# Order of the low parts, joint products, sums of squares, first up units and router in a one-core two-block kernel

**Profile.** The page is one execution under the profiler, slowest core; times in us unless marked ns, Lnnn a source line. Parts: engine busy times, 40 slices in busy tenths (PEclk is TensorE's granted clock), DMA queues, the critical chain, the costliest instruction groups (busy, mean ns, idle before and its releaser), DMA issues.

```text
span 1148.7 us, 17754 instructions
## 1 busy us (share of the span) xinstructions
PE 1099.5 (96%) x7038; PEld 803.4 (70%) x7038; DVE 648.0 (56%) x1342; ACT 395.6 (34%) x662; POOL 6.0 (1%) x21
## 2 busy tenths in 40 slices
PE   9899999999997999999999999999999999999994
PEld 5878778996897999999789995444444444443442
DVE  4899997726557899988898853222222222221213
ACT  5522326426454565556575321111111111111112
POOL 2000000000000000000000000000000000000000
PEclk9999999999999999999999989999999999999998
DMA  7444323544244666665453489999999999999993
GB/s 290 147 149 145 103 88 111 177 147 146 75 147 129 197 223 224 223 227 196 146 201 111 147 329 420 422 420 421 420 421 420 421 421 421 420 421 421 420 421 155
DMA packets 56550, 302.64 MB, mean 263 GB/s; under 512 B 6545, under 2 KB 7441, under 8 KB 31889
## 3 DMA queue, kind: packets, MB, share of 16 engines
q1 hardware_dynamic: 53712, 290.74, 66.2%
q10 hardware_dynamic: 2752, 10.72, 2.5%
HBM read 300.39 MB, written 1.05 MB: 262 GB/s over the span
## 4 chain that ended last, share of the span: by engine, by line
PE 77%; DMA 10%; DVE 9%; ACT 2%; issue 2%; SPq 0%; ACTq 0%; DVEq 0%
PE psum L1898 76%; DMA arena<-in_experts 5%; DMA sq<-in_experts 2%; DMA spare<-in_experts 2%; DVE arena L1076 2%; DVE arena L1079 2%; DVE w_low L1076 2%; ACT w_high L621 1%; PE psum L2575 0%; DVE x L1076 0%; DMA arena<-in_memT 0%; DVE h_low L1076 0%; DVE rt L1079 0%; DVE arena L1073 0%; ACT arena L857 0%
## 5 line engine op out<-in xcount | busy, mean ns | idle before, releaser
L1898 PE MATMUL psum<-arena 128*64 128x512 f32 (+5 forms) x1448 | 258.4, 450 | 8.8 <-DMA arena<-in_experts 2.6
L1898 PEld LDWEIGHTS psum<-arena 128*64 128x64 f32 (+2 forms) x1448 | 134.1, 161 | 133.9 <-issue 118.3
L1076 DVE TENSOR_TENSOR w_low<-ring,w_high 128x1024 fp32r<-128x1024 f32 x146 | 176.7, 1220 | 26.5 <-ACT w_high L621 26.2
L1898 PE MATMUL psum<-h_high,w_high 128*128 128x256 f32 x528 | 151.8, 288 | 8.3 <-DVE w_low L1076 4.8
L621 ACT CAST w_high<-ring 128x1024 fp32r<-128x1024 f32 x146 | 150.6, 1043 | 25.9 <-DMA ring<-in_stream 20.1
L1898 PE MATMUL psum<-h_low,w_high 128*128 128x256 f32 x528 | 149.0, 282 | 0.0
L1898 PE MATMUL psum<-h_high,w_low 128*128 128x256 f32 x528 | 148.9, 282 | 0.0
L1898 PE MATMUL psum<-y_high,w_high 128*128 128x256 f32 x480 | 137.2, 286 | 6.7 <-DVE y_low L1079 3.9
L1079 DVE SCALAR_TENSOR_TENSOR arena<-arena,psum 128x512 f32<-128x512 f32 (+1 forms) x44 | 29.1, 662 | 196.0 <-ACT arena L1026 188.9
L1898 PE MATMUL psum<-y_low,w_high 128*128 128x256 f32 x480 | 135.6, 282 | 0.0
L1898 PE MATMUL psum<-y_high,w_low 128*128 128x256 f32 x480 | 135.5, 282 | 0.0
(11 more groups left out here) (255 smaller groups left out, 1454.4 us busy)
## 6 DMA issues: line engine op xcount, KB each, us to landing
ring<-in_stream SPq DMA_DIRECT2D x180, 512.0 KB, 3.5
arena<-in_experts SPq DMA_DIRECT2D x88, 1024.0 KB, 26.3
parts<-in_experts SPq DMA_DIRECT2D x27, 1024.0 KB, 26.8
ring<-in_experts SPq DMA_DIRECT2D x27, 1024.0 KB, 26.5
spare<-in_experts SPq DMA_DIRECT2D x16, 1024.0 KB, 26.2
x<-in_experts SPq DMA_DIRECT2D x9, 1024.0 KB, 26.3
sq<-in_experts SPq DMA_DIRECT2D x8, 1024.0 KB, 26.5
h<-in_experts SPq DMA_DIRECT2D x8, 1024.0 KB, 26.4
```

What stands on the lines that cost most here:

```text
L1076: return dve.tensor_tensor(o, a, b, op)
L1898: return pe.matmul(o, a, b, start=start, stop=stop, skip_group_check=True)
```

**Timings so far.**

| | us |
|---|---|
| median of 3 runs | 1153.62 (1152.66 to 1155.85) |
| profiled execution, its own time | 1150.4 |
| its span | 1148.7 |
| TensorE busy in the span | 1099.5 (96%) |
| VectorE busy | 648.0 (56%) |
| ScalarE busy | 395.6 (34%) |
| chain that ended last: TensorE, DMA, VectorE | 77%, 10%, 9% |

**Task.**

```python
h = rms_norm(x, norm_mix_pre); q, k, v, u, gate_logits = split(h @ w_in)
lam_bar = exp(lam * dt)                       # per group and state, complex
_, states = associative_scan(combine, (decay, bu))      # s_t = lam_bar * s_(t-1) + bu_t
merged = gate_attn * (o_attn @ w_branch_attn) + gate_ssm * (o_ssm @ w_branch_ssm)
x = x + rms_norm(merged @ w_out, norm_mix_post)
x = x + rms_norm(memory_cross_attention(rms_norm(x), rms_norm(mem)), norm_xa_post)
up = causal_conv(rms_norm(x) @ w_up) + conv_b; gate, val = split(up)      # 2 x 2816 wide
x = x + rms_norm((gelu(gate) * val) @ w_down, norm_ffn_post)
h = x + hybrid_mixer(rms_norm_2(x)); y = h + hierarchical_moe(rms_norm_2(h)); out = rms_norm_2(y)
```

**Patch.** The low parts of the units u, q, k, v are put ahead of, or earlier within, the work on angles and the table, and ScalarE rounds all of u sooner. In each recurrence the two products with cosine and sine become one instruction of twice the size, before and behind the scan. For the two norms behind `out` and `xo`, VectorE adds the middle squares to the first, and TensorE sums four of eight tiles. The first four up units are multiplied input tile by input tile instead of one unit behind the other; the first down unit is moved between the up units of step 3, and the highs and lows around it are reordered. The router writes weights and ranks in place instead of copying them, and runs 5 instead of 12 filler matmuls.

```diff
-DOWNS = {j: [j - 2] for j in range(2, FT - 2)}
+DOWNS = {j: [j - 2] for j in range(3, FT - 2)}
+BESIDE = {3: 0}
...
-        UNITS += [("fg", i), ("fv", i)]
+        UNITS += [("fg", i)] + [("dn", BESIDE[j]) for j in (i,) if j in BESIDE] + [("fv", i)]
...
+HIGHS = {0: (UNIT_AT["fg", 3] + 1, UNIT_AT["dn", 0] + 1), 1: (UNIT_AT["dn", 1] + 1, UNIT_AT["fg", 4] + 1)}
+LOWS = {0: (("fv", 2), ("fg", 3), ("dn", 0)), 1: (("fv", 3), ("dn", 1), ("fg", 4)), 2: (None, None, None)}
+for j in range(3, FT):
+    LOWS[j] = (("fv", j + 1) if j + 1 < FT else ("dn", FT - 3), ("dn", j - 1) if j < FT - 3 else None,
+               ("fg", j + 2) if j + 2 < FT else None)
...
             operand_high(h0h, h, KT)
+            weights_high(UNIT_AT["u", 3] + 1)
...
-                weights_high(UNIT_AT[("fv", j)] + 1 + SPLIT_RING)
+                weights_high(max(UNIT_AT[("fv", j)] + 1 + SPLIT_RING, HIGHS.get(j, (0, 0))[0]))
...
+            def squares_added_between(norm):
+                for i in range(1, 3):
+                    dve.wait_ge(squares, 4 * (norm - 1) + i + 1)
+                    ins = tt_(sq[:, 0:2], sq[:, 0:2], sq[:, 2 * i:2 * i + 2], ALU.add)
+                    if i == 1:
+                        link(ins)
+                ins.then_inc(halved, 1)
...
             normed_split(0, h0h, h0l)
-            weights_low("u", 1)
+            weights_low("u", 2)
...
             norm_scale(1)
+            weights_low("q", 1)
...
+            weights_low("q", 2)
             link(dve.tensor_copy(powers[:, 0, 0], cos))
...
                 if k == 5:
-                    weights_low("k", 3)
+                    weights_low("v", 0)
                 if k == 6:
-                    weights_low("v", 2)
+                    weights_low("v", 3)
...
-                for key, i in {0: (("q", 1),), 1: (("q", 2),), 2: (("q", 3),), 3: (("k", 1),), 4: (("k", 2),),
-                               5: (("v", 1),), 6: (("v", 3),)}.get(k, ()):
+                for key, i in {0: (("q", 3),), 1: (("k", 0),), 2: (("k", 1),), 3: (("k", 2),), 4: (("k", 3),),
+                               5: (("v", 1),)}.get(k, ()):
                     weights_low(key, i)
...
-                tt_(m1, bank, turned(j, 0), ALU.mult)
-                tt_(m2, bank, turned(j, 1), ALU.mult).then_inc(h_freed["dve"], 1)
+                tt_(mrot, both_ways(bank), turned(j), ALU.mult).then_inc(h_freed["dve"], 1)
...
-                tt_(st[:, j % 4, 0:2], wr, turned(j, 0), ALU.mult)
-                tt_(st[:, j % 4, 2:4], wr, turned(j, 1), ALU.mult).then_inc(st_ready, 1)
+                tt_(st[:, j % 4].rearrange("p (w c) t -> p w c t", w=2), both_ways(wr), turned(j), ALU.mult
+                    ).then_inc(st_ready, 1)
...
+            squares_added_between(2)
             norm_scale(2)
...
+            weights_low("fg", 1)
+            squares_added_between(4)
             weights_low("fv", 1)
             norm_scale(4)
...
-            places(0)
             gather_matrix(0)
...
-            def norm_sum(norm, i):
-                pe.wait_ge(squares, 4 * (norm - 1) + i + 1)
-                for k in range(2 * i, 2 * i + 2):
+            def edge_sums(norm, added):
+                pe.wait_ge(halved, added)
+                for k in (0, 1, 6, 7):
+                    if k == 6:
+                        pe.wait_ge(squares, 4 * norm)
                     for tt in range(TT):
...
                 split_cols_pair(pb.bank(("xo", i)), "xo", i, (yh, yl), None, 0)
-                norm_sum(4, 2 * i - 4)
-                if i == 2:
-                    norm_sum(4, 1)
-            norm_sum(4, 3)
+            edge_sums(4, 5)
...
+            first_ups = [(j, c) for j in range(2) for c in range(2)]
+            for j in range(2):
+                xb.claim(pe, ("up", j))
+            for k in range(KT):
+                if k == 6:
+                    pe.wait_ge(halved, 6)
+                    halved_sums(STAT, sq)
+                pe.wait_ge(xg_low_in, 8 + k + 1)
+                for j, c in first_ups:
+                    w_high, w_low = split_unit((("fg", "fv")[c], j))
+                    tile = slice(k * P, k * P + P)
+                    ins = mm_split(xb.bank(("up", j))[:, c * T:c * T + T], (w_high[:, tile], w_low[:, tile]),
+                                   (yh[:, k], yl[:, k]), k == 0 and c == 0, k == KT - 1)
...
+            norm_spread(5)
+            for j in range(2, FT + 2):
                 if j < FT:
                     xb.claim(pe, ("up", j))
                     for c, key in enumerate(("fg", "fv")):
+                        if c and j in BESIDE:
+                            down_unit(BESIDE[j])
+                        split_tile_column(xb.bank(("up", j)), key, j, c, (yh, yl), None, 0)
...
-            for _ in range(12):
+            for _ in range(5):
                 mm(dbank[1][:, 0:P], ident[:], ones[:], True, True)
```

More of the change, by code:

```diff
@@ L83 @@
 LATE_RING = 6
+HIGHS = {0: (UNIT_AT["fg", 3] + 1, UNIT_AT["dn", 0] + 1), 1: (UNIT_AT["dn", 1] + 1, UNIT_AT["fg", 4] + 1)}
[3 more added lines that the diff above has]
+               ("fg", j + 2) if j + 2 < FT else None)
+LOWS[FT - 2] = (("fv", FT - 1), ("dn", FT - 4), None)
+LOWS[FT - 1] = (("dn", FT - 3), ("dn", FT - 2), None)
 def high_slot(m):
@@ L218, in program @@
         yT = view(21504, 4, T)
-        m1, m2, vr, wr = view(22528, 2, T), view(23040, 2, T), view(23552, 2, T), view(24064, 2, T)
+        mrot, vr, wr = view(22528, 2, 2, T), view(23552, 2, T), view(24064, 2, T)
         az, w1 = view(25600, 2, 384), view(26368, 2, 384)
@@ L859, in _ @@
                 ins.then_inc(acc_in, 1)
-                weights_high(UNIT_AT[("fv", j)] + 1 + SPLIT_RING)
+                weights_high(max(UNIT_AT[("fv", j)] + 1 + SPLIT_RING, HIGHS.get(j, (0, 0))[0]))
                 act.wait_ge(conv_g, j + 1)
                 act.activation(fs[:, b, 0], acc[:, b, 0], ACT.Square).then_inc(gelu_sq, 1)
-                weights_high(UNIT_AT[("fv", j)] + 2 + SPLIT_RING)
+                weights_high(max(UNIT_AT[("fv", j)] + 2 + SPLIT_RING, HIGHS.get(j, (0, 0))[1]))
                 if j == 3:
@@ L1275, in output_matrices, with turned, both_ways @@
                         cb_[64 * g:64 * g + 64], ALU.mult, ALU.subtract).then_inc(ssm_ready, 1)
-            def turned(j, which):
-                return rot[:, which, j].unsqueeze(1).to_broadcast([P, 2, T])
+            def turned(j):
+                return rot[:, :, j].unsqueeze(2).to_broadcast([P, 2, 2, T])
+            def both_ways(v):
+                return v.unsqueeze(1).to_broadcast([P, 2, 2, T])
             def recurrence(j):
@@ L1283, in recurrence @@
                 bank = hbk.bank(("bu", j))[:].rearrange("p (c t) -> p c t", c=2)
-                tt_(m1, bank, turned(j, 0), ALU.mult)
-                tt_(m2, bank, turned(j, 1), ALU.mult).then_inc(h_freed["dve"], 1)
+                tt_(mrot, both_ways(bank), turned(j), ALU.mult).then_inc(h_freed["dve"], 1)
                 dve.wait_ge(*hbk.read(("bu", j)))
-                tt_(vr[:, 0], m1[:, 0], m2[:, 1], ALU.add)
-                link(tt_(vr[:, 1], m1[:, 1], m2[:, 0], ALU.subtract))
+                tt_(vr[:, 0], mrot[:, 0, 0], mrot[:, 1, 1], ALU.add)
+                link(tt_(vr[:, 1], mrot[:, 0, 1], mrot[:, 1, 0], ALU.subtract))
                 r_ = rad[:, j:j + 1].to_broadcast([P, T])
@@ L1472, in scaled_up, with low_of @@
                     rb[:].unsqueeze(1).to_broadcast([P, 2, T]), ALU.mult).then_inc(x_freed["dve"], 1)
+            def low_of(unit):
+                if unit is not None:
+                    weights_low(*unit)
             squares_added(5)
@@ L1481, in _ @@
                     scaled_up(j)
[L1482 to L1485, removed]
+                low_of(LOWS[j][0])
                 dve.wait_ge(*xb.read(("up", j)))
@@ L1494, in _ @@
                 ins.then_inc(conv_g, 1)
[L1495 to L1498, removed]
+                low_of(LOWS[j][1])
                 dve.wait_ge(conv_g, j + 1)
@@ L1501, in _ @@
                 stt(fs[:, b, 0], fs[:, b, 0], 1.0 / GELU_C, acc[:, b, 0], ALU.add, ALU.mult).then_inc(gelu_in, 1)
[L1502 to L1505, removed]
+                low_of(LOWS[j][2])
                 dve.wait_ge(gelu_th, j + 2)
@@ L1514, in _ @@
             weights_low("v2", 0)
[L1515 to L1520, removed]
+            squares_added_between(6)
             weights_low("v2", 1)
@@ L1794, in _ @@
             link(tt_(wts, wts, rest, ALU.add))
-            link(tt_(selw.rearrange("p a (g e) -> p a g e", g=NG), wts.unsqueeze(2).to_broadcast(spread_groups),
-                     in_group, ALU.mult))
+            link(tt_(wall[:, :, 0:NE].rearrange("p a (g e) -> p a g e", g=NG),
+                     wts.unsqueeze(2).to_broadcast(spread_groups), in_group, ALU.mult))
             dve.wait_ge(rank_done, 1)
@@ L1802, in _ @@
             dve.wait_ge(*xb.read(("rank", 0)))
-            link(stt(lmask, selm, -1.0, lmask, ALU.add, ALU.add))
```

(50 more changed lines are left out.)

**Forecast.** TensorE was taken to set the time until the experts' weight loads fill the DMA queues from 665 us. Gains of 4 + 2.5 + 3 = 9.5 us of 1153.6 gave about 1144.5 us, range 1139.5 to 1150.

**Effect.** The edit hardly moved the run time (-0.39%).

| | before | after |
|---|---|---|
| median of 6 runs, us | 1154.38 | 1149.88 |
| lowest to highest, us | 1152.66 to 1157.1 | 1148.47 to 1151.3 |
| profiled execution, its own time, us | 1150.4 | 1149.5 |

The changed kernel is faster by 4.5 us: ratio 0.9961, 95% interval 0.9949 to 0.9973. The forecast was 9.5 us faster. The profiled execution of the kernel before lies 4 us under its median, so that the two traces differ by only 0.9 us at the end; stage by stage they still show what moved.

A forecast was written before the change was run, and what follows sets the result against it.

The forecast's parts named there:

- Gains ahead of the experts move the end: Dense stages before 665 us: what TensorE gains there moves the kernel's end by as much, as expert loads start sooner.
- A shorter router: Router, after 665 us: shortening it only lets TensorE catch up with loads that already fill the queues, 0 us.
- First projections and recurrences: First projections: early low parts remove most early waits, 4 us of 7.5, and the gain mostly passes the recurrences.
- joint products: Recurrences: 32 pairs of about 1.3 us, each estimated 0.1 us less on VectorE, give about 3 us.
- Two norms: Both norms: TensorE loses two of four sums each, 3.7 us together; VectorE's additions lie beside the last unit; 2.5 us counted.
- Up units: FFN start: four units by input tile fill the y_low wait, new order covers part of the low-part wait; 3 of 6.7 us.
- The way to the other side: Late VectorE table and recurrences, plus reordered weights delaying TensorE at the FFN's start, give everything back: 1157 us; slower 0.04.

**Why the prediction was half right.**

**The main cause.** The change was 4.5 us faster and not 9.5 mainly because the additions for the norm behind `xo` were put behind three weights' low parts in VectorE's order; besides, the 3 us forecast for the up units did not come. With those two additions ahead of these low parts, and nothing else altered, the kernel took 1145.63 us; with that norm left as before it took 1145.31 us; the change as made took 1149.88 us. Against the kernel before measured beside each, that is 8.1, 8.1 and 4.5 us faster. In the traces the way from the last squares to the first up matmul is 6.2 us before the change, 11.2 us after it, 6.4 us with the additions first and 6.3 us without them. Two more traces with the additions behind the low parts have 11.2 and 8.0 us.

**The number.** The measured 1149.88 us lies just inside the stated range of 1139.5 to 1150 us, by luck more than by its terms; 9.5 us off 1153.6 us is also 1144.1 us and not the 1144.5 us given. With the additions in the better place the kernel comes within about 1 us of the forecast, and that is in part luck too: there the projections' 4.5 us and some 3.3 us of the two norms (1.7 and 1.6 us by the traces), both more than forecast, stand in for the up units' 3 us.

**Gains ahead of the experts move the end: right.** The experts' loads keep the queues full from about 665 us, and TensorE's progress through the dense stages decides when they begin. From the last long run of dense matmuls to the use of the last load it takes 467.7 to 468.8 us in all eight traces, two of the kernel before and six with the change or parts of it, while that run itself begins between 647.9 and 652.9 us. A shorter router, priced at nothing, is inside this stretch; it was not tried alone, but the stretch is as long with it (467.8 to 468.8 us in five traces) as without it (467.7 to 468.7 us in three).

**First projections and recurrences, 4 us: right.** The lead behind the recurrences was 3.8 us in the trace, and with this part alone the kernel took 1149.19 us, 4.5 us less than before. VectorE did not take it back: it still waited 2.7 us for TensorE at the end of the recurrences. The joint products gave less than the 3 us counted. One of 1024 elements takes 1.22 us where two of 512 took 1.29 us, and a recurrence repeats after 4.51 instead of 4.63 us, which is about 2 us over 16. What the early low parts and the joint products are worth each by itself was not measured.

**Two norms, 2.5 us together: this step failed.** The prediction said that VectorE's additions lie beside the last unit. For the norm behind `out` that holds as far as the trace shows: the stretch with its sums shortened by 1.7 us; it was not tried alone. For the norm behind `xo` the sums taken off TensorE gave 1.6 us as well, but the additions stood behind three low parts, whose high parts come late there: ScalarE waited 1.86 us for a unit to land, and had squares to make between them. TensorE waited 2.05 us for them, then ran the remaining sums in 3.58 instead of 1.90 us and the filler matmuls behind them in 2.91 instead of 1.58 us, with a mean granted clock of 0.66 between 330 and 340 us. Net, this norm cost 3.3 us in the trace; by the times of the two kernels that mend it, 4.3 to 4.6 us between the medians and 3.6 us with each against the kernel before measured beside it. The Trainium skill ("TensorE: Matmul & The Clock Gate", the table at its head) calls the queues of ScalarE and VectorE strictly first in, first out; the trace agrees, as additions whose squares were ready at 326.14 us ran at 330.12 us.

**Up units, 3 us: this step failed too.** It said that four units by input tile fill the first wait and that the new order covers part of the second. The first half came: TensorE's wait for y_low fell from 3.9 to 0.9 us, and the second down unit began 6.5 us sooner, 4.3 us more than the 2.2 us of lead that it brought. By the fourth down unit the lead was back at 2.0 us. TensorE then met VectorE's pace: 2.92 us for the second hidden tile, with matmuls at half rate behind it, 1.23 and 0.86 us for low parts. The hidden tile of the fourth step was ready 2.0 us sooner than before, exactly the lead that was left. With the FFN put back to its old order the kernel took 1149.45 us, the same. The late additions are not what hid the gain: with the additions first, or with that norm as before, the stage from the first up matmul to the fourth down unit takes 53.2 us as well, with the wait of 2.9 us for the second hidden tile. In the old order it took 52.9 us in two traces, and 54.7 and 54.9 us in two others whose granted clock fell to 0.52 and 0.50 between 345 and 350 us, behind waits for y_low; so the new order may spare such a stretch in some executions, which the medians don't show. Rounding one weight sooner moved the waits and left the stage at 53.2 us. Whether VectorE's three low parts for a step or the landing of the weights sets this pace is not settled; in the changed kernel next to nothing was moved by DMA between 340 and 353 us (a share of 0.01 and less), as the four units that are multiplied together free their buffers together; in the kernel before, the pause ends about 350 us.

**The way to the other side.** It named reordered weights that make TensorE wait at the start of the FFN, and additions on VectorE that come late. Both happened, but not in the recurrences, and they took back about half of the gain instead of all of it.

**What to carry to other kernels.**

Work that is taken off the busy engine must go to a place in the other engine's order where its inputs are the last thing that it waits for: here two additions of 0.7 us each, behind three low parts whose high parts come late, cost more than the sums they spared, and two lines exchanged gave 3.6 to 4.3 us. A lead at the start of a steady stage is worth only what the slower partner can follow, so look at when that partner's products come a few steps on, and not at the first wait alone. Where a later stage is a full transfer queue, price a change by when that queue starts.

**What the runs showed of the hardware.**

The same wait is followed by a half-rate stretch in some executions and not in others. Ahead of the first mixer's output projection TensorE waits 2.40 us in all eight traces. Behind this wait four (both of the kernel before, the changed kernel, the one with one weight rounded sooner) kept a granted clock of 1.00 to 240 us, and the other four fell to a mean of 0.57 to 0.67 between 224 and 228 us. Six of the eight, two that kept it and four that fell, are of kernels with the same order of work up to there. The level is 1.2 instead of 2.4 GHz. At the kernel's end, too, the products behind the last loads run slower in some executions: from the last load's use it takes 27.5 to 27.7 us in three traces, with a granted clock of 1.00 between 1121 and 1130 us, and 29.0 to 29.3 us in five, with 0.81 there. The Trainium skill ("TensorE: Matmul & The Clock Gate", section "What's actually happening") says that a monitor of how busy TensorE was gates its clock between these two levels, and that the transition varies from run to run; the traces agree, as the same wait was followed by a fall in some of them only. So two single traces of such a kernel can't be subtracted to better than a few microseconds, and a stage is better compared by the length of its own way.
